# Decode logits ahead of the value transposes and the first two projection k-steps in each head pair

**Trace summary.** One profiled execution on the slowest core, in us unless ns is written; L12 is line 12 of the kernel. 1 busy time (PEld: TensorE's weight loads), 2 busy tenths in 40 slices (PEclk: granted clock), 3 DMA queues, 4 the chain that ended last, 5 costly groups with the idle time before them and its releaser, 6 DMA issues.

```text
span 2948.3 us, 43435 instructions
## 1 busy us (share of the span) xinstructions
PE 2835.5 (96%) x18210; PEld 2746.0 (93%) x18210; DVE 1349.3 (46%) x1795; ACT 833.0 (28%) x1314; POOL 158.0 (5%) x92
## 2 busy tenths in 40 slices
PE   7898999999999999999999999989999999999996
PEld 6898999999999999988888888879999999999995
DVE  6666354244244344444555544554542442442443
ACT  5556321111111122333334333342211110211222
POOL 1010200000000000210000000001000000000003
PEclk9999999999999999999999999989999999999998
DMA  3112211111111111222211222101111111111111
GB/s 122 36 36 66 76 43 39 53 48 38 51 50 41 48 50 39 59 82 66 73 52 58 73 80 66 51 30 44 43 40 56 45 43 52 43 43 53 43 41 70
DMA packets 86669, 158.10 MB, mean 54 GB/s; under 512 B 17490, under 2 KB 51506, under 8 KB 86354
## 3 DMA queue, kind: packets, MB, share of 16 engines
q1 hardware_dynamic: 86482, 155.33, 16.8%
HBM read 141.60 MB, written 13.70 MB: 53 GB/s over the span
## 4 chain that ended last, share of the span: by engine, by line
PE 92%; ACT 3%; DVE 2%; issue 2%; DMA 0%; POOL 0%; DVEq 0%; SPq 0%; ACTq 0%; POOLq 0%
PE psum L330 78%; PE psum L1023 4%; PE psum L1075 3%; PE psum L1047 2%; PE psum L1062 1%; PE psum L1008 1%; PE psum L1026 1%; DVE PTL L1430 0%; DVE SB L1405 0%; PE psum L877 0%; DVE X L1457 0%; ACT L678 0%; DVE VS L433 0%; ACT TM L692 0%; ACT L690 0%
## 5 line engine op out<-in xcount | busy, mean ns | idle before, releaser
L330 PE MATMUL psum<-XH,WH 128*128 128x352 f32 x2904 | 642.6, 329 | 1.7 <-issue 1.7
L330 PE MATMUL psum<-XH,WL 128*128 128x352 f32 x2904 | 628.8, 324 | 0.0
L330 PE MATMUL psum<-XL,WH 128*128 128x352 f32 x2904 | 628.5, 325 | 0.0
L312 ACT ACTIVATE WH<-WR 128x1024 fp32r<-128x1024 f32 (+2 forms) x217 | 215.3, 993 | 1041.0 <-PE psum L330 1029.8
L330 PEld LDWEIGHTS psum<-XH,WL 128*128 128x128 f32 x2904 | 499.2, 188 | 1.6
L330 PEld LDWEIGHTS psum<-XL,WH 128*128 128x128 f32 x2904 | 494.7, 188 | 1.6
L330 PEld LDWEIGHTS psum<-XH,WH 128*128 128x128 f32 x2904 | 490.0, 190 | 4.0 <-issue 2.3
L1315 DVE TENSOR_TENSOR X<-psum,X 128x1056 f32<-128x1056 f32 x64 | 80.5, 1258 | 383.3 <-PE psum L330 383.3
L321 DVE TENSOR_TENSOR WL<-WR,WH 128x1024 fp32r<-128x1024 f32 (+2 forms) x217 | 246.2, 1134 | 10.3 <-ACT WH L312 9.9
L330 PE MATMUL psum<-FYH,WH 128*128 128x352 f32 x1152 | 249.2, 324 | 0.0
L330 PE MATMUL psum<-FYH,WL 128*128 128x352 f32 x1152 | 248.3, 323 | 0.0
(11 more groups left out here) (206 smaller groups left out, 3435.8 us busy)
## 6 DMA issues: line engine op xcount, KB each, us to landing
WR<-in_wfi SPq DMA_DIRECT2D x96, 512.0 KB, 3.5
WR<-in_wfo SPq DMA_DIRECT2D x64, 384.0 KB, 3.0
WR<-in_wa SPq DMA_DIRECT2D x24, 512.0 KB, 3.6
WR<-in_wqkv SPq DMA_DIRECT2D x24, 512.0 KB, 4.5
X<-in_xT SPq DMA_DIRECT2D x16, 528.0 KB, 5.4
CC<-in_ck SPq DMA_DIRECT2D x128, 64.0 KB, 1.8
NF<-nf_scratch SPq DMA_DIRECT2D x16, 512.0 KB, 4.4
CC<-in_cv SPq DMA_DIRECT2D x128, 64.0 KB, 1.9
```

The lines of the kernel that those rows point to most:

```text
L312: nc.scalar.activation(WH[:, par, 0:n], WR[:, par, 0:n], ACT.Copy).then_inc(w_hi, 1)
L330: mm = nc.tensor.matmul(psum[0:m, 3 * slot + c, 0:CH], w, x[:, k, c * CH:(c + 1) * CH], start=(k == 0 and part == 0), stop=(k == nk - 1 an ...
```

**Starting point.**

| what | value |
|---|---|
| median of 3 runs | 2957.08 us (2952.91 to 2961.09) |
| profiled execution: time, span | 2950.17 us, 2948.3 us |
| TensorE (PE) busy | 2835.5 us, 96% of the span |
| VectorE (DVE), ScalarE (ACT) busy | 46%, 28% |
| chain that ended last | PE 92%, ACT 3%, DVE 2%, issue 2% |
| granted TensorE clock, mean | 0.975 of full speed |

**Reference program.**

```python
def one_block(args):                       # one block of 128 queries, per head
    q_blk, fq_blk, pos_blk = args
    s = jnp.einsum("bqhd,bkhd->bhqk", q_blk, k, preferred_element_type=jnp.float32) * scale
    s = s + fq_blk[..., :, None] - fk_t[:, :, None, :]
    s = jnp.where(kpos[None, :] <= pos_blk[:, None], s, -jnp.inf)
    pr = jax.nn.softmax(s, axis=-1)
    return jnp.einsum("bhqk,bkhd->bqhd", pr.astype(v.dtype), v)
```

**Change tried.** On TensorE the logits of unit 0 come first in each pair, then the transposes of the values, then the two k-steps. ScalarE's and VectorE's split of the values moves behind their softmax work on unit 0.

```diff
--- before.py
+++ after.py
@@ -801,12 +801,6 @@
                 act.wait_ge(acc_read, J_QKV + 3 * c + 2 + 6 * t)
                 nc.scalar.activation(QH[:, :], QS[:, 0:SEQ], ACT.Copy).then_inc(q_hi, 1)
                 nc.scalar.activation(KH[:, :], KS[:, 0:SEQ], ACT.Copy).then_inc(k_hi, 1)
-                wait(act, pv_done, u0)
-                act.wait_ge(v_t, 1 + 2 * c + 4 * t)
-                nc.scalar.activation(VH[:, :, :].rearrange("p a b -> p (a b)"), T_ps[:, 0:SEQ],
-                                     ACT.Copy).then_inc(v_hi, 1)
-                act.wait_ge(v_t, 2 + 2 * c + 4 * t)
-                nc.scalar.activation(VN[:, :], O_ps[0:NS, 0:P], ACT.Copy).then_inc(vn_rd, 1)
                 for v in range(UNITS + 2):
                     if v < UNITS:
                         rows, n = (2 * NS, DK) if v == 0 else (P, P * (UNIT_OF[v][1] + 1))
@@ -814,6 +808,13 @@
                         nc.scalar.activation(SB[0:rows, v % 2, 0:n], SB[0:rows, v % 2, 0:n], ACT.Exp,
                                              bias=nmax[0:rows, v:v + 1], scale=-1.0,
                                              accum_out=lsum[0:rows, v:v + 1]).then_inc(e_done, 1)
+                    if v == 0:
+                        wait(act, pv_done, u0)
+                        act.wait_ge(v_t, 1 + 2 * c + 4 * t)
+                        nc.scalar.activation(VH[:, :, :].rearrange("p a b -> p (a b)"), T_ps[:, 0:SEQ],
+                                             ACT.Copy).then_inc(v_hi, 1)
+                        act.wait_ge(v_t, 2 + 2 * c + 4 * t)
+                        nc.scalar.activation(VN[:, :], O_ps[0:NS, 0:P], ACT.Copy).then_inc(vn_rd, 1)
                     if v == 1:
                         act.wait_ge(t_done, u0 + v)
                         nc.scalar.activation(PTD[:, 0:4 * NS], T_ps[:, 0:4 * NS], ACT.Copy)
@@ -1076,16 +1077,13 @@
                                                   start=(kb == 0 and part == 0), stop=(kb == i and part == 2))
                     mm.then_inc(pv_done, 1)
 
-                values()
                 for v in range(UNITS + 2):
-                    if v == 0:
-                        for _ in range(KSTEPS[0]):
-                            project()
                     if v < UNITS:
                         logits(v)
-                    if v > 0:
-                        for _ in range(KSTEPS[v]):
-                            project()
+                    if v == 0:
+                        values()
+                    for _ in range(KSTEPS[v]):
+                        project()
                     if 1 <= v <= UNITS:
                         turn(v - 1)
                     if v >= 2:
@@ -1389,10 +1387,6 @@
                 dve.wait_ge(k_hi, c + 1 + 2 * t)
                 nc.vector.tensor_tensor(KL[:, :], KS[:, 0:SEQ], KH[:, :].bitcast(F32), ALU.subtract
                                         ).then_inc(k_lo, 1)
-                dve.wait_ge(v_hi, c + 1 + 2 * t)
-                nc.vector.tensor_tensor(VL[:, :, :].rearrange("p a b -> p (a b)"), T_ps[:, 0:SEQ],
-                                        VH[:, :, :].rearrange("p a b -> p (a b)").bitcast(F32), ALU.subtract
-                                        ).then_inc(v_lo, 1)
                 for v in range(UNITS + 1):
                     if v < UNITS:
                         rows, n = (2 * NS, DK) if v == 0 else (P, P * (UNIT_OF[v][1] + 1))
@@ -1423,6 +1417,11 @@
                         dve.wait_ge(rl_done, u0 + v + 1)
                         nc.vector.tensor_scalar(SB[0:rows, v % 2, 0:n], SB[0:rows, v % 2, 0:n],
                                                 linv[0:rows, v:v + 1], None, ALU.mult).then_inc(p_norm, 1)
+                    if v == 0:
+                        dve.wait_ge(v_hi, c + 1 + 2 * t)
+                        nc.vector.tensor_tensor(VL[:, :, :].rearrange("p a b -> p (a b)"), T_ps[:, 0:SEQ],
+                                                VH[:, :, :].rearrange("p a b -> p (a b)").bitcast(F32), ALU.subtract
+                                                ).then_inc(v_lo, 1)
                     if v >= 2:
                         m = P * (UNIT_OF[v - 1][1] + 1)
                         dve.wait_ge(pt_hi, u0 + v)
```

**After the run.** Change in run time: +0.89%.

The changed kernel takes 2982.18 us (median; 2979.58 to 2983.61), the kernel before, timed beside it, 2954.99 us: 27.2 us longer, a ratio of 1.0089 with a 95% interval of 1.0069 to 1.0108.

The account below looks back on a forecast made before the run. TensorE was taken to bound the kernel where the change acts. About 10 us of longer gaps plus about 6 us of lower clock, added to the kernel before, gave 2973 us, with a range of 2962 to 2984 us.

Parts of the forecast that it names:

- nothing moves the copies earlier: Start of a pair: copies into QD stay behind the split of q, so TensorE's idle stretch grows from 1.01 to about 3.11 us.
- the prompt logits' wait of 0.88 us: Before the prompt logits: the 0.88 us until VectorE has read the decode logits goes, hidden behind transposes and k-steps.
- the new order takes 11.36 us: Second pair, last product to prompt logits: 3.11 + 4.24 + 4.01 = 11.36 us, 1.2 us more than before.
- the gap's length costs about 10 us in all: Start of the pairs: seven pairs lose about 9 us, the last, without k-steps, an estimated 1 us; about 10 us in all.
- The clock: Work behind the gaps: a lower granted clock costs up to 1.64 us in each of seven pairs, 11 us; about 6 counted.
- The strongest way to end not slower: Around the gaps and first decode product: clock holds, denser work spares 1 us per pair; about 3 us left, 2960 us.

**Why the prediction was right, and which of its terms was too small.**

The change made the kernel 27.2 us slower (1.0089, 1.0069 to 1.0108); 2973 us was predicted, 2962 to 2984 as the range, and 2982.18 us came, near the upper end. The main cause: in the new order TensorE opens every pair with the decode logits, which wait for four small copies that VectorE makes only behind the split of q into a high part (ScalarE) and a low part (VectorE). So a gap of 3.2 to 3.5 us (2.24 in the first pair) stands there, 25.3 us over the eight pairs, and TensorE's granted clock falls to half in or just behind it in each pair. With the copies made first, and all else of the change kept, the kernel took 2946.44 us: the loss was gone.

The records of the two traces give the sizes. From the last product to the first prompt logits the eight pairs take 25.0 us more than before. The decode logits account for 16.4 us of it, which they take beyond 4.17 us each, their time at full clock with the copies made first; 1.6 us of slowed work in the fourth pair of the kernel before come off. So 14.7 us are the clock, and 10.3 us the length of the gaps, less the shorter waits that went.

Point by point:

- That nothing moves the copies earlier, because the split of q ahead of them waits for the last product, so that the gap grows from 1.01 to 3.11 us, was right: 3.17 us in the second pair, where ScalarE begins the high part of q 0.33 us behind the last product.
- That the prompt logits' wait of 0.88 us and the split of the values hide behind the transposes and k-steps (matmuls of the next pair's projections) was right. The second pair's prompt logits start with no wait, and with the split moved alone the kernel took 2958.82 us, within the interval of no difference.
- That the new order takes 11.36 us from the last product to the prompt logits, at full clock, was right: 11.35 us in the second pair with the gap filled by other matmuls.
- That the gap's length costs about 10 us in all was right: 10.3 us by the records. With the gap filled by 18 matmuls in seven pairs, so that the clock held in six of them, 12.7 us were left; the clock fall that the first pair kept is part of that.
- The clock was the term that was too small. Up to 1.64 us in each of seven pairs, 11 us, had been read from the one gap of that kind in the trace before, and only about half of it, 6 us, was counted, for which no number was given. The fall came in all eight pairs, and it cost the decode logits 1.62 us in the second pair (5.86 against 4.24 us) and 2.87 in the fourth (7.11). The 14.7 us by the records are more than the most that was allowed for; filling the gap gave back 14.5 us.
- The strongest way to end not slower, that the clock holds after the gaps and denser work spares the low clock around the first decode product, did not come: the clock fell at every gap, and its mean over 10 us from that product's start was 0.64 in the second pair, and 0.66 before.

The gap itself, and not what follows it, is the cause: with the same gap put into the old order, by a wait alone, the kernel took 2983.82 us, and there, in the second pair, it was the transposes and k-steps that ran at a clock of 0.56, while the decode logits behind them had 1.00 and 4.24 us.

The Trainium skill, in "TensorE: Matmul & The Clock Gate", part 1, section "What's actually happening", states that the throttled state is the default and that activity releases it. On the part of activity the traces agree: with 18 matmuls in the gap the granted clock of the second pair stayed at 1.00, where it was 0.71 over the decode logits behind the empty gap.

Two things stay open. From the decode product (the matmuls with the cached values) to the end of each pair, the eight pairs together grew by 5.6 us in the profiled run, with 69.8 us at half clock where it was 59.2. An estimate from these two, half of the 10.6 us, is 5.3 us, nearly all of it. In single profiles of the other kernels the time at half clock there lies between 56 and 70 us, also where six of the eight gaps are gone (67.4 us), so it is not shown to come from the gap. And whether the new order with early copies beats the old order with early copies was not tried: the 8.6 us gained over the kernel before belong to both edits together.

**What to carry to other kernels.**

When work is moved to the front of a stage, look up every producer that it waits for, and where each stands in its own engine's queue: the transposes and k-steps that used to stand there were also what hid the copies. Price a new TensorE gap twice, by its length and by the half clock behind it; here the second was at least as dear as the first. A short instruction that gates the next stage belongs ahead of the long ones in its queue, if its inputs are there: four copies of 0.17 us, moved ahead, turned 0.9% lost into 0.3% gained.

**What was not expected of the hardware.**

Falls of the clock behind gaps of about the same length did not last equally long: the records of the kernel after show 3.4 us at half clock in or behind the gap in five pairs and 6.8 us in three. Length alone does not decide it: with the gap put into the old order, gaps of 3.26 us brought 3.4 us in two pairs and 6.8 us in one. A single case in the trace before was therefore a poor price for the rest. Short gaps can do it as well: in the first pair with the copies made first, a wait of 1.10 us, with three matmuls and a wait of 1.77 us before it, was followed by decode logits of 5.52 us (1269.30 to 1274.82), while the gap of 1.01 us in the second pair of the kernel before left the clock at 1.00. The same short gaps can also end either way. In the eighth pair of the kernel before, waits of 0.63 and 1.43 us with the value transposes between them left the clock at full; with only the split of the values moved, the same two waits in the same pair were followed by half clock, and the decode logits took 5.85 us.
